# Two buffers for the normed rows and four instead of five expert_u rows in flight, in a PEER expert stage

**Trace summary.** The page is one execution under the profiler, slowest core; times in us unless marked ns, Lnnn a source line. Parts: engine busy times, 40 slices in busy tenths (PEclk is TensorE's granted clock), DMA queues, the critical chain, the costliest instruction groups (busy, mean ns, idle before and its releaser), DMA issues. The chain is left out here.

```text
span 4520.5 us, 42119 instructions
## 1 busy us (share of the span) xinstructions
PE 3727.2 (82%) x13135; PEld 2091.0 (46%) x13135; DVE 2904.5 (64%) x5482; ACT 886.9 (20%) x1835; POOL 1549.4 (34%) x1376
## 2 busy tenths in 40 slices
PE   7799947888854776888848988998899899889995
PEld 1344425555543335777834434444444444444442
DVE  1222325456632222788877889888889898878777
ACT  0111114444411110255541110011111011111110
POOL 1000000000004420000005657666666676666765
PEclk9899977766776887899968999999999999999998
DMA  8211121100015424556529989999999999999997
GB/s 327 87 45 44 44 84 62 47 24 23 24 41 170 117 75 155 200 218 242 198 83 375 338 335 369 376 362 379 372 379 385 367 380 377 384 350 391 389 383 290
DMA packets 372730, 1049.80 MB, mean 232 GB/s; under 512 B 31293, under 2 KB 106109, under 8 KB 367362
## 3 DMA queue, kind: packets, MB, share of 16 engines
q0 software_dynamic: 179728, 649.93, 38.4%
q1 hardware_dynamic: 192818, 397.62, 24.3%
HBM read 979.79 MB, written 67.35 MB: 232 GB/s over the span
## 5 line engine op out<-in xcount | busy, mean ns | idle before, releaser
L2227 PE MATMUL psH<-XT,e_uT 128*128 128x512 f32 x2048 | 968.4, 615 | 84.5 <-ACT e_uT L2264 84.5
L2240 PE MATMUL psY<-e_v,e_W 128*128 128x512 f32 x2048 | 889.1, 595 | 22.3 <-DVE e_W L2306 21.1
L2357 DVE SCALAR_TENSOR_TENSOR acc<-pick_v,pick_w,acc 128x1024 f32<-128x1024 f32 x571 | 733.6, 1285 | 243.9 <-DMA pick_v<-in_expert_v,ids 201.9
L2167 POOL DMA_INDIRECT pick_u<-in_expert_u,ids x576 | 719.6, 1249 | 390.8 <-DVE pick_dot L2341 258.4
L2175 POOL DMA_INDIRECT pick_v<-in_expert_v,ids x576 | 664.8, 1154 | 289.5 <-issue 154.8
L2341 DVE CUSTOM_DVE_ANT_0 e_junk<-pick_u,x_rows 128x1024 bf16<-128x1024 f32 x576 | 702.7, 1220 | 24.0 <-DMA pick_u<-in_expert_u,ids 12.2
L2240 PEld LDWEIGHTS psY<-e_v,e_W 128*128 128x128 f32 x2048 | 390.8, 191 | 518.1 <-issue 487.8
L2227 PEld LDWEIGHTS psH<-XT,e_uT 128*128 128x128 f32 x2048 | 382.1, 198 | 476.1 <-issue 376.6
L400 PE MATMUL ps_p<-w_in_sb,hT 128*128 128x512 f32 x1008 | 441.1, 597 | 0.0
L400 PEld LDWEIGHTS ps_p<-w_in_sb,hT 128*128 128x128 f32 x1008 | 190.6, 191 | 231.5 <-issue 230.6
L2264 ACT ACTIVATE e_uT<-psU 128x512 f32<-128x512 f32 x256 | 149.6, 594 | 738.9 <-PE psU L2219 738.6
(11 more groups left out here) (446 smaller groups left out, 4317.8 us busy)
## 6 DMA issues: line engine op xcount, KB each, us to landing
w_query_sb<-in_w_query SPq DMA_DIRECT2D x36, 2048.0 KB, 8.1
e_u<-in_expert_u SPq DMA_DIRECT2D x128, 512.0 KB, 8.1
e_v<-in_expert_v SPq DMA_DIRECT2D x128, 512.0 KB, 10.9
G_d<-G_stage SPq DMA_DIRECT2D x16, 2048.0 KB, 9.7
e_g<-G_d SPq DMA_DIRECT2D x32, 1024.0 KB, 25.1
w_ada<-in_w_ada SPq DMA_DIRECT2D x12, 2048.0 KB, 8.3
w_in_sb<-in_w_in SPq DMA_DIRECT2D x1, 14368.0 KB, 42.3
pick_u<-in_expert_u,ids POOLq DMA_INDIRECT x576, 9.1
```

The lines of the kernel that those rows point to most:

```text
L2167: pool.indirect_dma_start(gu[:, i % NGU, :], None, io["expert_u"][0], bass.IndirectOffsetOnAxis(ids[:, q % 2, j:j + 1], 0)).then_inc(pu_in ...
L2227: m = pe.matmul(psH[a % 2][:, :], uT[:, a % 2, j, :], XT[:, j, :], start=j == 0, stop=j == KD - 1)
L2240: m = pe.matmul(psY[i % NY][:, :], W[:, (b * NBK + t) % NW, k * P:(k + 1) * P], v[:, t, half_cols(half)], start=t == 0, stop=t == NBK - 1)
L2357: dve.scalar_tensor_tensor(out=sums_q, in0=gv[:, i % NGV, :], scalar=wgt[:, m % 2, o:o + 1], in1=sums_q, op0=ALU.mult, op1=ALU.add).then_i ...
```

**Old kernel.**

| | before |
|---|---|
| median of 3 runs | 4562.76 us (4561.92 to 4566.1) |
| the profiled execution | 4522.2 us, span 4520.5 us |
| first and last dot product of a pick start at | 2389.4 and 4478.7 us |
| busy: PE, DVE, ACT, POOL | 3727.2, 2904.5, 886.9, 1549.4 us |
| gathers of expert_u: issue to landing, min / median / max | 4.8 / 9.1 / 19.6 us |
| GpSimd idle before the four loads of normed rows, until a dot product | 47.1 us |

**Computes.**

```python
PEER_HEADS = 8; PEER_NKEYS = 128; PEER_TOPK = 16     # 16384 experts, 128 picks for each row

def peer(xf, w_query, sub_keys_a, sub_keys_b, expert_u, expert_v):
    ...
    experts = jnp.take_along_axis(cand_idx, pos, axis=-1).reshape(T, PEER_HEADS * PEER_TOPK)
    gates = jax.nn.softmax(top_s.astype(jnp.float32), axis=-1).reshape(T, PEER_HEADS * PEER_TOPK)
    ...
    def block(args):
        xb, eb, gb = args
        act = jax.nn.gelu(jnp.einsum('tkd,td->tk', expert_u[eb], xb), approximate=False)
        return jnp.einsum('tk,tkd->td', gb * act, expert_v[eb])
```

**Modification.** The buffer of normed rows is doubled. The rows of a job are loaded during the job before (at its 25th pick, once the job before that one has made its dot products), so the wait for all dot products at a job's first pick is gone. The room comes from the expert_u ring, which goes from five buffers to four. The first job's normed rows and the first scores are issued in another order.

```diff
-    NGU, NGV, PB, LAG = 5, 4, 8, 12
+    NGU, NGV, PB, LAG = 4, 4, 8, 12
...
-        xg, acc = sb("x_rows", [P, D]), sb("acc", [P, 2, D])
+        xg, acc = sb("x_rows", [P, 2, D]), sb("acc", [P, 2, D])
...
-        xg_in, xr_in, fold_in, y_kept = pool_dma_sem("x_rows_in"), pool_dma_sem("x1_rows_in"), pool_dma_sem("fold_in"), pool_dma_sem("y_rows_kept")
+        xg_in = [pool_dma_sem(f"x_rows_in{i}") for i in range(2)]
+        xr_in, fold_in, y_kept = pool_dma_sem("x1_rows_in"), pool_dma_sem("fold_in"), pool_dma_sem("y_rows_kept")
...
-            load_scores(1)
...
+            def load_rows_of(q):
+
+                if q == QS:
+                    for half in range(2):
+                        pool.dma_start(xg[half * NS:(half + 1) * NS, q % 2, :], hf_d[hf_at(NT):hf_at(NT) + NS, :]).then_inc(xg_in[q % 2], 16)
+                else:
+                    if q >= 2:
+                        pool.wait_ge(dotted, first[q - 1])
+                    at = hf_at(jobs[q][0])
+                    pool.dma_start(xg[:, q % 2, :], hf_d[at:at + P, :]).then_inc(xg_in[q % 2], 16)
+
+            load_rows_of(QS)
+
             def fetch_u(i):
                 q = job_of(i)
-                tile, j = jobs[q][0], i - first[q]
+                j = i - first[q]
                 if j == 0:
                     if q >= 1:
                         pool.wait_ge(made, q)
-                        if q + 1 < len(jobs):
-                            load_scores(q + 1)
-                        pool.wait_ge(dotted, i)
-                    if q == QS:
-                        for half in range(2):
-                            pool.dma_start(xg[half * NS:(half + 1) * NS, :], hf_d[hf_at(NT):hf_at(NT) + NS, :]).then_inc(xg_in, 16)
-                    else:
-                        pool.dma_start(xg[:, :], hf_d[hf_at(tile):hf_at(tile) + P, :]).then_inc(xg_in, 16)
+                    if q + 1 < len(jobs):
+                        load_scores(q + 1)
+                if j == KEEP and q + 1 < len(jobs):
+                    load_rows_of(q + 1)
                 if i >= NGU:
                     pool.wait_ge(dotted, i - NGU + 1)
...
                 if i == first[q]:
-                    dve.wait_ge(xg_in, 16 * (q + 2))
+                    dve.wait_ge(xg_in[q % 2], 16 * (q // 2 + 1 + (q % 2 == QS)))
...
-                dve.tensor_tensor_reduce(junk[:, :], gu[:, i % NGU, :], xg[:, :], 1.0, 0.0, ALU.mult, ALU.add,
+                dve.tensor_tensor_reduce(junk[:, :], gu[:, i % NGU, :], xg[:, q % 2, :], 1.0, 0.0, ALU.mult, ALU.add,
```

**Outcome.** The kernel now needs 1.9% more time.

| | before | after |
|---|---|---|
| median | 4564.76 us (4561.92 to 4569.73, 6 runs) | 4652.66 us (4645.66 to 4658.59, 6 runs) |
| ratio to before | | 1.0191, 95% interval 1.0178 to 1.0204 |
| span of the profiled execution | 4520.5 us | 4656.9 us |
| first dot product of a pick starts at | 2389.4 us | 2429.9 us |

The kernel became slower, by 88 us. One caution for reading the two profiles side by side: the profiled execution of before reached the last stage 40 to 47 us earlier than every other profiled execution here, in stages that the change does not touch. So the traces are compared within the last stage only, from the copy of the first job's ids (2353.9 us before, 2400.4 us after) to the end: 2166.6 us before and 2256.5 us after. That is +90 us, and it agrees with the medians.

The account below looks back on a forecast made before the run. The prediction took VectorE and the gathers to set the pace in the last stage. Late expert_v rows (+65 us) less border waits (-34 us) gave +31 us, so 4594 us was forecast, range 4528 to 4665.

Parts of the forecast that it names:

- late expert_v rows: Last stage, VectorE's sums: 165 us of expert_v waits outside the borders should rise by about 65 us.
- the job borders: Four job borders in the last stage: removing VectorE's expert_v waits of about 8.5 us each saves 34 us.
- The mechanism: Last stage, GpSimd's in-order issue: with four buffers expert_u gathers wait one pick later, delaying expert_v gathers and making VectorE wait.
- The delay itself: GpSimd in the last stage: each expert_v gather goes out about 2.5 us later, more where choosing stands between.
- The forecast's loop: Last stage, issues to landing, sum and dot product: 14.4 us for four picks, 3.6 us each; before 2.9 us each.
- The other side: Last-stage DMA queue only shortens, landing 9.1 to 7 us; little lost, 34 us saved, 4535 us; faster overall 0.28.

**Why the prediction was right in direction and wrong in size.**

The prediction forecast a loss of 31 us, made up of +65 us from late expert_v rows and -34 us from the job borders. The change cost 88 us (4652.7 against 4564.8 us, ratio 1.0191, interval 1.0178 to 1.0204). The mechanism was right, and the step that failed is the size of the first term: +65 us was forecast, and 95 to 100 us was measured. The second term was too large as well: 34 us was forecast, and 10 to 20 us was measured.

**Main cause.** With four instead of five expert_u buffers, GpSimd's expert_u gather waits for a dot product one pick later, and the expert_v gather that stands behind it in the same order goes out later too. The time from an expert_v gather to VectorE being ready for its rows (its lead) fell from a median of 10.8 to 8.5 us, and VectorE's waits for these rows rose from 201.9 to 293.1 us in total. Shown by experiment: with the same four buffers and the expert_v gathers issued 12 instead of 13 picks behind, the kernel took 4552.4 us instead of 4652.7; with five buffers and a lag of 14 it took 4651.9 us. The loss follows the order of issue and not the depth of the expert_u ring. The Trainium skill says the same of where such a wait sits ("DMA: Bandwidth & Descriptors", Anatomy of one DMA — SWDGE (gpsimd) path): "DMA engines do not wait on semaphores", the wait is made by the issuing engine before it dispatches. The trace agrees: 519.9 us of GpSimd idle stand before expert_u gathers, and 0.30 us between an expert_u gather and the expert_v gather behind it.

**The term for late expert_v rows** was put at +65 us. The four-buffer ring alone, in the kernel before, cost 95 us (4662.4 against 4567.1), and 100 us beside the doubled rows (4652.7 against 4552.2). The delay itself was forecast well: the expert_v gather was to go out about 2.5 us later, and the lead fell by 2.3 us. What failed is the step from there to 65 us, an estimate with no sum behind it, held down because rows in a shorter queue would land sooner. They did land sooner: the median landing of expert_v rows fell from 9.0 to 7.3 us. That did not hold the loss to 65 us. The prediction took waits for expert_v rows outside the borders to rise from 165 us (168 by its own rows) to 230; they were 293 us, now with no long border wait among them (the longest was 5.3 us).

The forecast's loop could not have given the size. It had 3.6 us a pick with the shorter ring against 3.2 us of VectorE's own work, but a pick already took 3.71 us before, and it took 3.86 us after. Its loop was two issues of 1.4 us, the landing, a sum of 1.3 and a dot product of 1.2 us, for four picks. With the landing of 7.3 us that is 12.6 us, or 3.15 us a pick, which would mean no loss at all. A loop of medians leaves out the spread. VectorE waits whenever one landing is longer than its lead: the median lead was 10.8 us against a median landing of 9.0 before, and 8.5 against 7.3 after. The landings still reached 18.0 us, and VectorE waited for expert_v rows at 200 sums instead of 125.

**The term for the borders** was put at -34 us, from the 8.91 and 8.08 us that VectorE waited behind the first two. The other two waits of that kind were 7.80 and 8.69 us, so the four came to 33.5 us:

```profile
3571.55 1.29 DVE L2357 SCALAR_TENSOR_TENSOR acc<-pick_v,pick_w,acc 128x1024 f32<-128x1024 f32 x1 [7.80 <-DMA pick_v<-in_expert_v,ids]
...
4042.77 1.28 DVE L2357 SCALAR_TENSOR_TENSOR acc<-pick_v,pick_w,acc 128x1024 f32<-128x1024 f32 x1 [8.69 <-DMA pick_v<-in_expert_v,ids]
```

The waits were read rightly, but removing them saved less than they measured. The doubled rows alone took 4552.2 us (ratio 0.9975, 0.9963 to 0.9986), 11 to 15 us less than before; beside the shorter ring they were worth 10 us (4662.4 against 4652.7). With the first scores issued at the head as before, five buffers and the doubled rows saved about 20 us (ratio 0.9953, 0.9938 to 0.9968). In the trace of that kernel VectorE's waits for expert_v rows fell by 32 us (201.9 to 170.1), but the stretch over the four borders was only 24 us shorter (1638.2 instead of 1661.9 us), and the last job then took 4 us longer. Why the rest came back was not tested.

**A step that was not in the prediction.** The reordered start was taken as harmless. It shortened the set-up by 6 us (from the copy of the ids to the first dot product 35.5 us before, 29.5 us after), but then TensorE and VectorE lost more than that: to the first summed pick it took 71.1 us before, 81.0 us after and 83.0 us with the doubled rows alone, and 71.2 us once the load of scores was put back at the head.

**The other side** of the forecast was that with a DMA share near 1 the queue would only shorten, the landing falling from 9.1 to 7 us, and the kernel would take 4535 us. The landing did fall to 7.3 us, but the kernel took 4652.7 us: a shorter landing was not enough where the lead fell by more. A DMA share of 0.99 in the busiest jobs was no proof that the transfers could not be starved: over the stretch with the four borders the share was 0.98 at 369 GB/s before and 0.96 at 353 GB/s after.

**What to carry to other kernels.**

Where one engine issues the transfers of two rings in a fixed order, the depth of one ring and the lag to the other belong together: after changing the depth, try shifting the lag by the same number, and look at which ring the issuing engine waits for. Here one buffer less and one pick less of lag cancelled out, and one buffer more and one pick more of lag did too. Size a later issue by comparing its lead with the time to landing, pick by pick: a loop of medians missed the waits here. Test whether the room for a new buffer is really needed: here five buffers and the doubled rows fitted together, so the ring did not have to be cut.

**What the runs showed of the hardware.**

- An expert_u gather of 512 KB took a median of 9.1 us to land before (4.8 to 19.6), in a stage at about 370 GB/s. The Trainium skill's fit for one DMA from GpSimd ("DMA: Bandwidth & Descriptors", Anatomy of one DMA — SWDGE (gpsimd) path) is 2.0 us plus bytes over 436e3, an estimate of 3.2 us for this size. The fastest gather before, one of expert_v, took 4.4 us, and the trace decides: under this load half of the gathers took over 9 us.
- In the set-up of the stage GpSimd stood 7.01 us between two small operations with a drain between them, when a 1 MB load had been issued just ahead; with no load ahead the same gap was 0.19 us, and with the load put back ahead it was 7.01 us again:

```profile
2369.39 0.23 POOL L2144 MEMSET e_ident<- 128x128 f32 x1
2376.63 0.29 POOL L2146 TENSOR_SCALAR_AFFINE_SELECT e_ident<-e_ident 128x128 f32<-128x128 f32 x1 [7.01 <-issue]
```

```profile
2409.90 0.20 POOL L2144 MEMSET e_ident<- 128x128 f32 x1
2410.29 0.29 POOL L2146 TENSOR_SCALAR_AFFINE_SELECT e_ident<-e_ident 128x128 f32<-128x128 f32 x1 [0.19 <-issue]
```

The first pair is from before, the second from the kernel with the doubled rows alone. The load ahead causes the gap, then. Before, the load was issued at 2368.68 us and landed at 2376.39, just ahead of the second operation; that the drain waited for the landing is the plain reading and was not tested by itself. Removing this gap did not help: the kernel without it was the slower one at the start of the stage (83.0 us from the copy of the ids to the first summed pick, against 71.2 us with the load ahead).
